# Selector matmuls for the SSD decay matrix, reordered pass-2 stages and staggered attention scores

## The edit

In pass 2, the decay exponents of a block were made by a float32 matmul of a triangular matrix with `Rm`, which GpSimd built for each block. The change transposes the cumulative sums once for each tile, splits them into two bf16 parts, spreads each head's row with selector matmuls (8 for each block), and adds the negative cumulative sum of the other index on VectorE from PSUM to SBUF (`xp`), from which ScalarE takes the exponential. The products with dt (`xdtb`) move from VectorE to GpSimd and get a second buffer; the add of `t1` and `t2` moves from GpSimd to VectorE; the eight sums of squares become one square and one reduction. The front is split in two and the post stage is split in two, and they alternate. In attention, the scores of head kh+1 are emitted ahead of the value product of head kh; three PSUM banks hold scores and two hold projections (two and three before); the last add of the rotary step moves from VectorE to GpSimd.

```diff
-        mmb = Rot(self.banks[2:5])
-        sb = Rot(self.banks[5:7])
+        mmb = Rot(self.banks[2:4])
+        sb = Rot(self.banks[4:7])
         ob = self.banks[7]
...
-            mk.op(mk.dve if DBG.get("nopool", 1) else mk.pool, lambda e: e.tensor_tensor(out=dst_ap, in0=t1[:, 0:ntok], in1=t2[:, 0:ntok], op=ALU.add),
+            mk.op(mk.dve if DBG.get("nopool", 0) else mk.pool, lambda e: e.tensor_tensor(out=dst_ap, in0=t1[:, 0:ntok], in1=t2[:, 0:ntok], op=ALU.add),
                   reads=[t1, t2], writes=[dst_T])
...
-                for kh in range(4):
+                def qk_stage(kh):
                     pbase = 64 * (kh % 2)
                     kc = kh // 2
                     pT = pTr.next()
...
+                    return pT
+
+                pT_next = qk_stage(0)
+                for kh in range(4):
+                    pT = pT_next
+                    if kh + 1 < 4:
+                        pT_next = qk_stage(kh + 1)
                     ov = ob[:, :].rearrange("p (a b) -> p a b", a=4)
                     for r in range(4):
...
-        smr = Rot([A.alloc(f"p_sm{i}", [128, 256], F32) for i in range(2)])
-        Rmr = Rot([A.alloc(f"p_Rm{i}", [128, 4, 128], F32) for i in range(6)])
-        Er = Rot([A.alloc(f"p_E{i}", [128, 4, 128], BF16) for i in range(4)])
+        smr = Rot([A.alloc(f"p_sm{i}", [128, 384], F32) for i in range(2)])
+        sel = A.alloc("p_sel", [128, 32, 128], BF16, dma=True)
+        mk.dma(mk.pool, sel[0:64].rearrange("p a b -> p (a b)"), self.k_sel, sel, reads=[W], writes=[sel], max_dma_last_dim=4096)
+        aThr = Rot([A.alloc(f"p_aTh{i}", [128, 128], BF16) for i in range(2)])
+        aTlr = Rot([A.alloc(f"p_aTl{i}", [128, 128], BF16) for i in range(2)])
+        Er = Rot([A.alloc(f"p_E{i}", [128, 4, 128], BF16) for i in range(2)])
+        xpr = Rot([A.alloc(f"p_xp{i}", [128, 4, 128], F32) for i in range(2)])
...
-        xdtb = [A.alloc(f"p_xdt{d}", [128, 2048], BF16) for d in range(2)]
+        xdtr = Rot([[A.alloc(f"p_xdt{d}_{i}", [128, 2048], BF16) for d in range(2)] for i in range(2)])
...
             mk.op(mk.act, lambda e: e.activation(out=sm[:, 64:128], in_=bk[:, 0:64], func=AF.Exp), reads=[bk], writes=[sm])
+            mk.op(mk.act, lambda e: e.activation(out=sm[:, 192:256], in_=bk[:, 0:64], func=AF.Identity, scale=-1.0), reads=[bk], writes=[sm])
+            mk.op(mk.act, lambda e: e.activation(out=sm[:, 256:320], in_=bk[:, 0:64], func=AF.Identity), reads=[bk], writes=[sm])
+            bkT = mmb.next()
+            mk.op(mk.pe, lambda e: e.transpose(bkT[0:64, 0:128], sm[:, 256:320], self.identf[:]), reads=[sm, self.identf], writes=[bkT])
+            aTh, aTl = aThr.next(), aTlr.next()
+            mk.op(mk.dve, lambda e: e.tensor_copy(out=aTh[0:64, :], in_=bkT[0:64, 0:128]), reads=[bkT], writes=[aTh])
+            mk.op(mk.dve, lambda e: e.tensor_tensor(out=aTl[0:64, :], in0=bkT[0:64, 0:128], in1=aTh[0:64, :], op=ALU.subtract), reads=[bkT, aTh], writes=[aTl])
             for hf in range(2):
...
+            return sm, aTh, aTl
+
+        def p2_front_main(t, bufs, pre):
+            xs_t, BTt, CTt, z_t, hpf, hpb, hres = bufs
+            sm, aTh, aTl = pre
+            xdtb = xdtr.next()
             for d in range(2):
                 x_ = xdtb[d]
-                mk.op(mk.dve, lambda e: e.tensor_tensor(out=x_[:].rearrange("p (h c) -> p h c", h=32),
+                mk.op(mk.pool, lambda e: e.tensor_tensor(out=x_[:].rearrange("p (h c) -> p h c", h=32),
                                                          in0=xs_t[:].rearrange("p (h c) -> p h c", h=32),
                                                          in1=dt_all[:, t, d * 32:(d + 1) * 32].unsqueeze(2).to_broadcast([128, 32, 64]), op=ALU.mult),
                       reads=[xs_t, dt_all], writes=[x_])
             for g in range(8):
                 for d in range(2):
-                    Rm = Rmr.next()
-                    mk.op(mk.pool, lambda e: e.tensor_tensor(out=Rm[:], in0=self.tri[:, d, :].unsqueeze(1).to_broadcast([128, 4, 128]),
-                                                             in1=sm[:, d * 32 + 4 * g:d * 32 + 4 * g + 4].unsqueeze(2).to_broadcast([128, 4, 128]),
-                                                             op=ALU.mult),
-                          reads=[self.tri, sm], writes=[Rm])
                     eb = ebr.next()
                     msk = self.neghi if d == 0 else self.neglo
-                    mk.op(mk.pe, lambda e: e.matmul(eb[:, :], self.tri[:, 2 + d, :], Rm[:].rearrange("p a b -> p (a b)"), start=True, stop=False),
-                          reads=[self.tri, Rm], writes=[eb], inc=False)
-                    mk.op(mk.pe, lambda e: e.matmul(eb[:, :], self.ident[:], msk[:], start=False, stop=True),
-                          reads=[self.ident, msk], writes=[eb])
+                    mk.op(mk.pe, lambda e: e.matmul(eb[:, :], self.ident[:], msk[:], start=True, stop=False),
+                          reads=[self.ident, msk], writes=[eb], inc=False)
+                    for r in range(4):
+                        h = 4 * g + r
+                        mk.op(mk.pe, lambda e: e.matmul(eb[:, r * 128:(r + 1) * 128], sel[32 * d:32 * d + 32, h, :], aTh[32 * d:32 * d + 32, :],
+                                                        start=False, stop=False),
+                              reads=[sel, aTh], writes=[eb], inc=False)
+                        mk.op(mk.pe, lambda e: e.matmul(eb[:, r * 128:(r + 1) * 128], sel[32 * d:32 * d + 32, h, :], aTl[32 * d:32 * d + 32, :],
+                                                        start=False, stop=(r == 3)),
+                              reads=[sel, aTl], writes=[eb], inc=(r == 3))
+                    xp = xpr.next()
+                    mk.op(mk.dve, lambda e: e.tensor_tensor(out=xp[:], in0=eb[:, :].rearrange("p (a b) -> p a b", a=4),
+                                                            in1=sm[:, 192 + 32 * d + 4 * g:192 + 32 * d + 4 * g + 4].unsqueeze(2).to_broadcast([128, 4, 128]),
+                                                            op=ALU.add),
+                          reads=[eb, sm], writes=[xp])
                     E = Er.next()
-                    mk.op(mk.act, lambda e: e.activation(out=E[:].rearrange("p a b -> p (a b)"), in_=eb[:, :], func=AF.Exp), reads=[eb], writes=[E])
+                    mk.op(mk.act, lambda e: e.activation(out=E[:].rearrange("p a b -> p (a b)"), in_=xp[:].rearrange("p a b -> p (a b)"), func=AF.Exp),
+                          reads=[xp], writes=[E])
                     mk.op(mk.dve, lambda e: e.tensor_tensor(out=Mall[:, 2 * g + d], in0=E[:],
                                                             in1=cbs[:, g, :].unsqueeze(1).to_broadcast([128, 4, 128]), op=ALU.mult),
                           reads=[E, cbs], writes=[Mall])
-            return sm
-
-        def p2_ystage(t, bufs, sm):
+            return sm, xdtb
+
+        def p2_ystage(t, bufs, smx):
+            sm, xdtb = smx
             xs_t, BTt, CTt, z_t, hpf, hpb, hres = bufs
+            pend = None
+
+            def fin(g_, Ab_, t1_):
+                mk.op(mk.dve, lambda e: e.tensor_tensor(out=yall[:, g_ * 256:(g_ + 1) * 256], in0=Ab_[:, 0:256], in1=t1_[:], op=ALU.add),
+                      reads=[Ab_, t1_], writes=[yall])
+
             for g in range(8):
                 Ab, Bb = ABr.next()
                 self.mm_group(Ab, Ab[:, 256:512], [(CTt[:, g, :], hpf[:, g * 256:(g + 1) * 256])], [CTt, hpf])
@@ -903,23 +943,27 @@
                 mk.op(mk.dve, lambda e: e.tensor_tensor(out=t2[:].rearrange("p (a b) -> p a b", a=4), in0=Bb[:, 0:256].rearrange("p (a b) -> p a b", a=4),
                                                         in1=sm[:, 96 + 4 * g:96 + 4 * g + 4].unsqueeze(2).to_broadcast([128, 4, 64]), op=ALU.mult),
                       reads=[Bb, sm], writes=[t2])
-                mk.op(mk.pool, lambda e: e.tensor_tensor(out=t1[:], in0=t1[:], in1=t2[:], op=ALU.add), reads=[t1, t2], writes=[t1])
-                mk.op(mk.dve, lambda e: e.tensor_tensor(out=yall[:, g * 256:(g + 1) * 256], in0=Ab[:, 0:256], in1=t1[:], op=ALU.add),
-                      reads=[Ab, t1], writes=[yall])
-        def p2_post(t, bufs, sm):
+                mk.op(mk.dve, lambda e: e.tensor_tensor(out=t1[:], in0=t1[:], in1=t2[:], op=ALU.add), reads=[t1, t2], writes=[t1])
+                fin(g, Ab, t1)
+
+        def p2_post(t, bufs, smx):
+            sm = smx[0]
             xs_t, BTt, CTt, z_t, hpf, hpb, hres = bufs
             cond = 1 if t < 2 else 0
             mk.op(mk.dve, lambda e: e.tensor_tensor(out=t3[:], in0=yall[:], in1=z_t[:], op=ALU.mult), reads=[yall, z_t], writes=[t3])
-            for g in range(8):
-                mk.op(mk.act, lambda e: e.activation(out=un[:, g * 256:(g + 1) * 256], in_=t3[:, g * 256:(g + 1) * 256], func=AF.Square,
-                                                     accum_out=sm[:, 128 + g:129 + g]),
-                      reads=[t3], writes=[un, sm])
```

(43 more changed lines are left out.)

## The program it belongs to

```python
# attention, for each block of 128 queries: window of 3 blocks and 256 context keys
s = jnp.einsum('bqkgd,bskd->bkgqs', qb, kb).astype(jnp.float32) * scale
...
p = sink_softmax(s, sink_kg, mask).astype(vb.dtype)
return jnp.einsum('bkgqs,bskd->bqkgd', p, vb)
...
# SSD, for each chunk of 128 tokens and each of two directions, 32 heads in 8 groups
a_cs = jnp.cumsum(da, axis=2)
...
diff = a_cs[:, :, :, None] - a_cs[:, :, None, :]
lower = jnp.tril(jnp.ones((SSD_CHUNK, SSD_CHUNK), dtype=bool))[:, :, None, None]
lmat = jnp.exp(jnp.where(lower, diff, -jnp.inf))
cb = jnp.einsum('bcqgn,bcsgn->bcqsg', cm, bm)
y_diag = jnp.einsum('bcqsg,bcqsgr,bcsgrp->bcqgrp', cb, lmat, xdt)
y_off = jnp.einsum('bcqgn,bcgrpn,bcqgr->bcqgrp', cm, h_prev, jnp.exp(a_cs))
...
# gate, group RMS norm, output projection
u = y.reshape(bsz, n, SSD_WIDTH) * jax.nn.silu(z.astype(f32))
u = rms_normalize(u.reshape(bsz, n, SSD_GROUPS, SSD_WIDTH // SSD_GROUPS))
return (u.reshape(bsz, n, SSD_WIDTH) * norm_w) @ w_out
```

## Baseline

| | before |
|---|---|
| median of 2 runs | 13904.34 us (13870.11 to 13938.58) |
| profiled execution: time, span | 14024.81 us, 14023.3 us |
| spans of the 8 cores | 13848.8 to 14023.3 us |
| TensorE matmul busy | 7580.9 us (54%) |
| VectorE busy | 5457.1 us (39%) |
| ScalarE busy | 3738.8 us (27%) |
| GpSimd busy | 3320.9 us (24%) |
| DMA | 785.27 MB, mean 56 GB/s |
| chain that ended last, by engine | PE 38%, DVE 24%, POOL 12%, issue 11%, ACT 11%, DMA 3% |

### Profiler output for the unedited kernel

One profiled execution on the slowest core, in us unless ns is written; L12 is line 12 of the kernel. 1 busy time (PEld: TensorE's weight loads), 2 busy tenths in 40 slices (PEclk: granted clock), 3 DMA queues, 4 the chain that ended last, 5 costly groups with the idle time before them and its releaser, 6 DMA issues.

```text
span 14023.3 us, 130935 instructions; the slowest of 8 cores (13848.8 to 14023.3 us)
## 1 busy us (share of the span) xinstructions
PE 7580.9 (54%) x38636; PEld 3661.5 (26%) x38636; DVE 5457.1 (39%) x7963; ACT 3738.8 (27%) x6476; POOL 3320.9 (24%) x2612
## 2 busy tenths in 40 slices
PE   2666663667411455655546666556681115555555
PEld 1222222333211222332222222223331112232222
DVE  1322216773122444444432222267802224444444
ACT  0233332224311222222223333222351112222222
POOL 1010110000344433333310010100004444343433
PEclk6766666778555666666666666567775557766666
DMA  7001102222222211111120000122222221111111
GB/s 114 34 26 34 37 26 69 44 69 68 82 86 86 72 53 53 53 53 53 49 61 26 34 29 31 57 50 50 68 73 86 84 94 58 45 51 45 51 44 44
DMA packets 578118, 785.27 MB, mean 56 GB/s; under 512 B 375296, under 2 KB 394752, under 8 KB 573328
## 3 DMA queue, kind: packets, MB, share of 16 engines
q1 hardware_dynamic: 533072, 702.89, 15.4%
q0 software_dynamic: 44352, 74.00, 3.4%
HBM read 584.39 MB, written 266.37 MB: 61 GB/s over the span
## 4 chain that ended last, share of the span: by engine, by line
PE 38%; DVE 24%; POOL 12%; issue 11%; ACT 11%; DMA 3%; DVEq 1%; ACTq 0%; POOLq 0%; SPq 0%
PE bank L343 25%; DVE arena L693 8%; PE bank L876 8%; ACT arena L558 4%; POOL arena L785 3%; POOL arena L793 3%; POOL arena L906 3%; DVE arena L796 3%; DVE arena L415 2%; ACT arena L914 2%; PE bank L878 2%; ACT arena L697 1%; DVE arena L900 1%; DVE arena L930 1%; DVE arena L690 1%
## 5 line engine op out<-in xcount | busy, mean ns | idle before, releaser
L343 PE MATMUL bank<-arena 128*128 128x512 bf16 (+7 forms) x29664 | 5224.5, 339 | 2845.1 <-POOL arena L785 946.2
L343 PEld LDWEIGHTS bank<-arena 128*128 128x128 bf16 (+1 forms) x29664 | 2484.5, 115 | 5431.2 <-issue 4548.9
L876 PE MATMUL bank<-arena,tri 128*128 128x512 f32 x2112 | 1297.8, 701 | 125.2 <-POOL arena L870 123.6
L870 POOL TENSOR_TENSOR arena<-tri,arena 128x512 f32<-128x512 f32 x1056 | 1254.0, 1222 | 256.5 <-ACT arena L853 234.1
L693 DVE SCALAR_TENSOR_TENSOR arena<-arena 128x4356 f32<-128x4356 f32 x256 | 1217.3, 4755 | 27.8 <-DVE arena L693 1.4
L558 ACT ACTIVATE arena<-bank 128x512 bf16<-128x512 f32 x1296 | 774.0, 597 | 1361.0 <-PE bank L343 1305.6
L882 DVE TENSOR_TENSOR arena<-arena 128x512 bf16<-128x512 bf16 x1056 | 773.3, 732 | 785.6 <-ACT arena L881 748.8
L785 POOL TENSOR_TENSOR arena<-arena 128x2048 bf16<-128x2048 bf16 x136 | 491.9, 3617 | 1718.1 <-DVE arena L783 1718.1
L881 ACT ACTIVATE arena<-bank 128x512 bf16<-128x512 f32 x1056 | 630.9, 597 | 902.7 <-PE bank L878 704.0
L574 POOL TENSOR_TENSOR arena<-arena 128x256 bf16<-128x256 f32 x272 | 181.9, 669 | 2854.2 <-DVE arena L571 2347.9
L796 DVE TENSOR_TENSOR arena<-arena,bank 128x512 f32<-128x512 f32 x544 | 373.9, 687 | 1111.6 <-POOL arena L793 1038.9
(11 more groups left out here) (107 smaller groups left out, 7764.3 us busy)
## 6 DMA issues: line engine op xcount, KB each, us to landing
arena<-h_scr SPq DMA_DIRECT2D x202, 512.0 KB, 4.5
arena<-xs_scr SPq DMA_DIRECT2D x202, 512.0 KB, 4.5
hprev_scr<-arena SPq DMA_DIRECT2D x136, 512.0 KB, 3.0
arena<-hprev_scr SPq DMA_DIRECT2D x132, 512.0 KB, 5.8
h_scr<-arena SPq DMA_DIRECT2D x102, 512.0 KB, 2.9
z_scr<-arena SPq DMA_DIRECT2D x68, 512.0 KB, 2.6
arena<-btok_scr SPq DMA_DIRECT2D x136, 256.0 KB, 4.6
arena<-z_scr SPq DMA_DIRECT2D x66, 512.0 KB, 6.8
```

What stands on the lines that cost most here:

```text
L343: mk.op(mk.pe, lambda e, l=l, r=r, i=i: e.matmul(out_ap, l, r, start=(start and i == 0), stop=(stop and i == n - 1)), reads=reads, writes= ...
L870: mk.op(mk.pool, lambda e: e.tensor_tensor(out=Rm[:], in0=self.tri[:, d, :].unsqueeze(1).to_broadcast([128, 4, 128]), in1=sm[:, d * 32 + 4 ...
L876: mk.op(mk.pe, lambda e: e.matmul(eb[:, :], self.tri[:, 2 + d, :], Rm[:].rearrange("p a b -> p (a b)"), start=True, stop=False), reads=[se ...
```

## Forecast, written ahead of the run

No engine is full; handoffs set the time in pass 2 and attention. Pass 2 changes by about 0 to 1 us a tile, attention gains 340 us in all, giving 13,570 us, between 13,250 and 13,900 us.

## Measured

New time over old: 1.0258, so slower.

| | before | after |
|---|---|---|
| median | 13938.49 us (10 runs) | 14291.69 us (11 runs) |
| lowest to highest | 13870.11 to 13996.29 us | 14232.76 to 14347.59 us |
| ratio | | 1.0258, 95% interval 1.0231 to 1.0285 |
| TensorE matmul busy | 7580.9 us | 7555.0 us |
| VectorE busy | 5457.1 us | 6126.1 us |

What follows compares the result with a forecast made beforehand.

Steps and rivals of the forecast that it cites:

- Attention: Attention, 68 tiles: staggered heads and a third score bank save some 260 us a layer, rotary costs 40; some 170 kept.
- The block loop: Pass 2: add, exponential, multiplication and handoffs make 2.0 us a block instead of 1.31, 11 us more over 16 blocks.
- The y stage: Pass 2: 1.04 us of idle becomes a VectorE add of about 0.4 us; 8 times 0.6, or 5 us, go.
- The start of the front: Pass 2: loses 4.49 us of dt products and most of a 4.31 us wait, gains a 4 us chain; 5 us net.
- The post stage: Pass 2: one more load of ScalarE's table is balanced by transposes already done when VectorE needs them; no separate size given.
- The sign of being wrong: Pass 2: block loop at 2.6 us, limited by TensorE's nine small matmuls, gives 14,250 us; chance of slower 0.12.

## Review

### Why the prediction was wrong

The forecast was a gain of 334 us, from 13904.34 to 13,570 us, out of attention alone, with pass 2 (the SSD output stage, 66 tiles) about even. The kernel took 14291.69 us where it had taken 13938.49 us. Pass 2 has four parts that matter here: the y stage adds up a tile's outputs on VectorE, the start of the front makes the next tile's cumulative sums, the block loop its decay blocks, and the post stage gates and normalizes the outputs.

**The main cause.** The loop that builds the 16 decay blocks of a tile became a chain in which VectorE and ScalarE take turns. VectorE adds, ScalarE takes the exponential, VectorE multiplies, and only then comes the next add, since VectorE executes in order: 1.98 us a block, of which VectorE stands still for 0.95 us. Before, VectorE had one operation in it, the chain stood on TensorE, and a block took 1.2 to 1.3 us (17.9 us in layer 3 and 19.4 us in layer 1, less 0.34 us from the start of the last multiplication to the next step, over 15 intervals). The loop grew by 13.5 us a tile in layer 1 and 15.0 us in layer 3, 938 us in 66 tiles. This loss was in the forecast, at 11 us a tile or 726 us; the gain in the y stage that was to make up for half of it didn't come. With the add of the next block emitted ahead of the multiplication, and nothing else changed, the loop took 24.1 instead of 32.8 us and the kernel 13732.02 us, 560 us less and 1.3% below the kernel before. With four of the eight selector matmuls of each block left out, the loop kept its 1.98 us and the kernel took 14281.76 us: the matmuls were not the limit.

Point by point:

- *Attention.* The forecast was 340 us from scores emitted one head ahead and a third score bank. In the two traces attention became 318 us shorter in the mean of the cores; with attention's part of the change put alone into the kernel before, that kernel took 13666.27 us, 281 us less. The waits fell as forecast (128 us of the value product's wait for the exponentials went, the scores' wait for a bank halved); the size was nearly right.
- *The block loop.* The forecast gave 2.0 us a block, from add, exponential, multiplication and handoffs in sequence; 1.98 us was measured. The mechanism was right. The price was put too low, at 11 us a tile instead of 13.5 to 15.0. The old pace of 1.31 us a block was read from one slow tile: its loop took 20.8 us from the first multiplication on, where the means of core 2 were 19.4 and 17.9 us, which makes 1.4 and 2.9 us. The rest is the reload of ScalarE's table (1.28 us), which stands inside the loop and makes its first block 3.13 instead of 1.98 us long; the forecast had set it against a gain in the post stage, below.
- *The y stage: the step that failed.* "The y stage loses a round trip to GpSimd ... so 8 times 0.6, or 5 us, go." The round trip went, but the stage grew by 1.2 us a tile, an error of 6.2 us or 410 us in 66 tiles, the largest of the sum. The add that came to VectorE reads two tiles in SBUF, and the dt products that went to GpSimd ran beside just this stage in the trace. Whenever GpSimd was executing, the add waited to the end of that instruction: 2.77 and 2.46 us instead of 0.43 us, 1073 ns in the mean of 528. With the dt products held back until the output projection, the y stage took 14.4 and 15.4 us and the kernel 14005.92 us, 286 us less. So 4.4 us of the 6.2 are this collision. The other 1.8 us are a size: undisturbed, the stage gained 3.2 us on the kernel before and not 5, since a group of heads went from 2.13 to 1.72 us, 0.4 and not 0.6 us less. The forecast counted what each engine would do and did not ask what would run at the same time.
- *The start of the front.* 5 us a tile were forecast from the dt products that leave VectorE and the wait for the first block, against the new chain of cumulative sums; 5.2 and 3.9 us were measured. Right in layer 1, 1.1 us less in layer 3.
- *The post stage.* The forecast set one more load of ScalarE's table against transposes that are already done when VectorE needs them. The stage became 1.8 us shorter: 1.3 us are VectorE's wait for the transposes, which is gone (1.26 us in the tile from which the forecast was read), the rest the new sum of squares, which had no term. The load costs 1.15 us in the block loop. Right.
- *The sign of being wrong.* The forecast said that the kernel would end at 14,250 us if TensorE's small matmuls held the block loop at 2.6 us. The time came close to that by chance: the loop ran at 1.98 us, VectorE and ScalarE set it, and the same matmuls kept up with 1.50 us a block once VectorE's order was changed.

So gains and a loss, all foreseen, were to cancel in pass 2; the loss came, dearer by 2.5 to 4 us a tile, and of the gains the y stage's was smaller than forecast and eaten by the other engine's new work. Without that collision alone the kernel would still not have been faster (14005.92 us, 0.5% above the kernel before): the loop outweighs it.

The Trainium skill, on the page "SBUF — State Buffer", section "SBUF: two separate sides", says that VectorE and GpSimd share a pair of ports that is locked for a whole instruction by whichever starts first, and names VectorE operations with two SBUF inputs, beside a GpSimd operation that reads SBUF, among those that need it. The traces agree: the delayed adds with two SBUF operands ended 0.28 us behind GpSimd's instruction, and operations with one operand in PSUM took 0.41 us beside it. The other direction, GpSimd waiting for VectorE, isn't shown here.

### What to carry to other kernels

When a step is inserted into a loop on an engine that already has a later step of the same iteration, write down that engine's order: if the later step waits for another engine, the loop runs at the sum of the chain, however idle each engine looks, until the next iteration's first step is emitted ahead of it (here 1.98 us a block, and 1.50 us after that). When work moves between VectorE and GpSimd, look for what VectorE executes in that time and where its operands lie, and hold the GpSimd work back to a stretch in which VectorE reads PSUM or is idle. Read the pace of a loop from the mean over many tiles, not from one.

### What the runs showed of the hardware

A VectorE instruction with both operands in SBUF (128x256 float32, 0.43 us) took up to 3.64 us beside GpSimd, since it waited to the end of GpSimd's instruction. The bf16 multiplication in the block loop, also with both operands in SBUF, had the same trouble before the change, when GpSimd built the operands of TensorE's matmuls there: 732 ns in the mean of 1056, and 434 ns after. All 598 of the 1056 that took over 0.6 us ended 0.28 us behind the end of a GpSimd instruction.

TensorE stayed at the lower of its two levels (granted clock 0.50) through 18 us in which it was busy without a gap, in the staggered loop, whose matmuls are eight of 32 rows by 128 columns and one of 128 rows by 512 columns a block; ahead of this loop it had been idle for 8 us. In the loop of the kernel before, with float32 matmuls of 128 rows by 512 columns, also almost always busy (18.78 of 19.00 us), it was granted 0.81. What makes the difference no run here separates.
